# Memory keys by row blocks in two pairs of banks, with the squares of x, the cached values and the memory values moved

**Profiler page.** How to read it: one execution, slowest core, us unless ns; L and a number is a source line. 1 busy time by engine, 2 the same in 40 slices (tenths; PEclk the granted TensorE clock), 3 DMA queues, 4 the chain that set the end, 5 groups by cost and what they waited for, 6 DMA issues and landing times.

```text
span 1325.9 us, 27603 instructions
## 1 busy us (share of the span) xinstructions
PE 1319.6 (100%) x10156; PEld 1294.4 (98%) x10156; DVE 854.1 (64%) x1313; ACT 632.8 (48%) x921; POOL 113.7 (9%) x163
## 2 busy tenths in 40 slices
PE   9999999999999999999999999999999999999999
PEld 8999999989999999999999999999999999999999
DVE  7768888775666578656554666564656655556664
ACT  7765666688444466434332443333434333344332
POOL 0021001210523112000001000001000001000000
PEclk9999999999999999999999999999999999999999
DMA  9985445755847855765548645447654546754554
GB/s 382 327 249 183 149 146 184 218 168 191 317 156 209 298 179 191 285 206 165 168 161 316 205 157 175 161 165 281 234 173 157 174 159 249 274 160 156 175 166 159
DMA packets 77693, 272.74 MB, mean 206 GB/s; under 512 B 8604, under 2 KB 17644, under 8 KB 75952
## 3 DMA queue, kind: packets, MB, share of 16 engines
q1 hardware_dynamic: 59184, 215.51, 48.0%
q0 software_dynamic: 18304, 56.31, 12.9%
q10 hardware_dynamic: 144, 0.09, 0.0%
HBM read 259.12 MB, written 13.77 MB: 206 GB/s over the span
## 4 chain that ended last, share of the span: by engine, by line
PE 92%; DVE 3%; DMA 2%; ACT 2%; issue 1%; SPq 0%; DVEq 0%; ACTq 0%
PE g L552 87%; PE m L552 4%; DMA raw<-in_stream 2%; DVE wlo L1551 1%; ACT arena L1056 1%; DVE b_lo L1537 0%; ACT whi L1074 0%; DVE arena L1534 0%; DMA arena<-in_memT 0%; DVE arena L1537 0%; PE m L757 0%; PE m L812 0%; PE m L786 0%; DVE a_lo L1537 0%; ACT b_hi L1056 0%
## 5 line engine op out<-in xcount | busy, mean ns | idle before, releaser
L1551 DVE TENSOR_TENSOR wlo<-raw,whi 128x1024 fp32r<-128x1024 f32 x388 | 475.2, 1235 | 304.9 <-ACT whi L1074 288.3
L1074 ACT ACTIVATE whi<-raw 128x1024 fp32r<-128x1024 f32 x388 | 408.7, 1060 | 458.4 <-PE g L552 403.3
L552 PE MATMUL g<-a_hi,whi 128*128 128x288 f32 x1632 | 350.6, 297 | 0.0
L552 PE MATMUL g<-a_lo,whi 128*128 128x288 f32 x1632 | 347.2, 295 | 0.0
L552 PE MATMUL g<-a_hi,wlo 128*128 128x288 f32 x1632 | 346.3, 295 | 0.0
L552 PE MATMUL g<-b_lo,whi 128*128 128x288 f32 x1344 | 288.3, 295 | 0.0
L552 PE MATMUL g<-b_hi,whi 128*128 128x288 f32 x1344 | 288.2, 295 | 0.0
L552 PE MATMUL g<-b_hi,wlo 128*128 128x288 f32 x1344 | 287.0, 295 | 0.0
L552 PEld LDWEIGHTS g<-a_hi,whi 128*128 128x128 f32 x1632 | 260.4, 188 | 4.3 <-issue 3.4
L552 PEld LDWEIGHTS g<-a_lo,whi 128*128 128x128 f32 x1632 | 262.3, 188 | 0.0
L552 PEld LDWEIGHTS g<-a_hi,wlo 128*128 128x128 f32 x1632 | 260.6, 188 | 0.0
(11 more groups left out here) (193 smaller groups left out, 747.3 us busy)
## 6 DMA issues: line engine op xcount, KB each, us to landing
raw<-in_stream SPq DMA_DIRECT2D x388, 512.0 KB, 3.6
arena<-v_scratch POOLq DMA_DIRECT2D x8, 2048.0 KB, 12.5
arena<-in_state_C POOLq DMA_DIRECT2D x16, 512.0 KB, 8.9
arena<-in_kdT POOLq DMA_DIRECT2D x8, 512.0 KB, 9.8
arena<-in_cache_mem_v POOLq DMA_DIRECT2D x8, 512.0 KB, 9.4
out_s_C<-arena POOLq DMA_DIRECT2D x8, 512.0 KB, 4.1
arena<-in_xT SPq DMA_DIRECT2D x4, 576.0 KB, 8.8
arena<-in_memT SPq DMA_DIRECT2D x4, 512.0 KB, 7.1
```

The lines of the kernel that those rows point to most:

```text
L552: return pe.matmul(out, lhsT, rhs, start=start, stop=stop, skip_group_check=True)
L1074: act.activation(whi[:, s], raw[:, s], ACT.Copy).then_inc(sem["hi_done"], 1)
L1551: dve.tensor_tensor(wlo[:, s], raw[:, s], f32(whi[:, s]), SUB).then_inc(sem["chunk_split"], 1)
```

**Timings so far.**

| what the profile shows | |
|---|---|
| TensorE busy | 1319.6 us, 100% of the span |
| VectorE, ScalarE busy | 854.1 us (64%), 632.8 us (48%) |
| chain that ended last | TensorE 92% |
| granted TensorE clock | 1.00 in every stretch looked at |
| transfers, 5 to 46 us | 395 to 436 GB/s, busy share 0.99 to 1.07 |
| wlo of one chunk on VectorE, mean | 1235 ns |
| two preparations of a_hi on ScalarE | 1.09 us |
| stretch of the chain, from 77.52 us | 7.56 us for a stream chunk to land |

**Reference program.**

```python
def memory_kv(mem, norm_mem, wk, wv, k_norm):
    mn = rms_norm(mem, norm_mem)
    k = rms_norm((mn @ wk).reshape(B, N_MEM, X_HEADS, X_HD), k_norm)    # wk: 2048 x 512
    v = (mn @ wv).reshape(B, N_MEM, X_HEADS, X_HD)
    return k, v

h = rms_norm(x, p['norm_mix'])
proj = h @ p['w_in']                                                    # 2048 x 4360
...
a_out, new_k, new_v = swa_step(q_a, k_a, v_a, win_k, win_v, p['sinks'], rel_bias)   # cached window keys, values
...
x = x + cross_attend(rms_norm(x, p['norm_x']), mem_k, mem_v, p['wq_x'], p['q_norm_x'], p['wo_x'])
u = rms_norm(x, p['norm_ffn']) @ p['w_up']
x = x + jnp.square(jax.nn.relu(u)) @ p['w_down']
```

**Change tried.** The first 8 chunks are streamed by row blocks, the two column blocks of a row block one behind the other, and one column block adds up in banks M[2:4] instead of G; all four tiles are copied out in step 8. The preparations of the memory are spread over more steps, two to a step after the first, and those of x by three from step 4. The squares of x stand together in step 9, where the split of chunk 12 comes after them. The wait for the memory's preparations in the load queue moves behind chunk 10. The cached window values and the first two bias tiles are sent after the new window keys and values. The chunks of the memory values go through `first_chunk`, which multiplies whi before it waits for wlo.

```diff
+X_AT = 9
-    out = tiles(w["wk_x"][0], every, range(0, XW, CW))
+    out = []
+    for r in every:
+        out += tiles(w["wk_x"][0], (r,), range(0, XW, CW))
...
-                if j == 0:
+                if j == 2:
                     sp.wait_ge(sem["mem_hi"], 16)
                     sp.wait_ge(sem["mem_lo"], 16)
...
-        for kt in range(12, KT):
-            beside[0].append(("mem_prep", kt))
+        for kt in range(8, KT):
+            beside[kt // 2 - 4].append(("mem_prep", kt))
         for kt in range(KT):
-            beside[2 + kt // 2].append(("x_prep", kt))
+            beside[4 + (kt + 1) // 3].append(("x_prep", kt))
         for j in range(3):
-            beside[10 + j].append(("x_squares", j))
+            beside[X_AT].append(("x_squares", j))
...
-            def first_chunk(c, t, src, first, last, tokens, kt0, each):
+            def first_chunk(c, t, src, first, last, tokens, kt0, each, banks=None):
-                            g = G[(t + j) % GB]
+                            g = banks[j] if banks else G[(t + j) % GB]
...
-                pe.wait_ge(sem["swa_cache"], 32)
+                pe.wait_ge(sem["swa_cache"], 16)
...
             def dec_out():
+                pe.wait_ge(sem["swa_vals"], 16)
...
-                if g <= KVA:
-                    first_chunk(c, 2 * g, 1 if g < KVA else 0, c % 4 == 0, c % 4 == 3, g < KVA, CK * (c % 4), each)
+                if g < KVA:
+                    first_chunk(c, 2 * (c % 2), 1, c < 2, c >= 6, True, CK * (c // 2), ("mem_hi", "mem_lo"),
+                                banks=G[2:4] if c % 2 else M[2:4])
+                elif g == KVA:
+                    first_chunk(c, 2 * g, 0, c % 4 == 0, c % 4 == 3, False, CK * (c % 4), each, banks=G[0:2])
...
-                chunk(CH_MV + n, TL_MV + 2 * (n // 4), 1, n % 4 == 0, n % 4 == 3, True, kt0=CK * (n % 4))
+                first_chunk(CH_MV + n, TL_MV + 2 * (n // 4), 1, n % 4 == 0, n % 4 == 3, True, CK * (n % 4), None)
...
-                for kt in range(CK * c, CK * c + CK):
+                for kt in range(4 * (c > 0) + 2 * (c > 1), 4 + 2 * c):
                     mem_prep(kt)
...
             for c in range(4 * WOUT):
-                split(c + RING - 1)
+                if c != X_AT:
+                    split(c + RING - 1)
                 for what in beside[c]:
                     if what[0] in do:
                         do[what[0]](*what[1:])
+                if c == X_AT:
+                    split(c + RING - 1)
...
-                if c % 4 == 3 and c // 4 != KVA or c == 4 * KVA + 4:
-                    q = c // 4 if c % 4 == 3 else KVA
+                for q in (0, 1) if c == 4 * KVA else (KVA,) if c == 4 * KVA + 4 else (c // 4,) if c > 4 * KVA + 3 and c % 4 == 3 else ():
...
             move(kwT, ins["kwT"], sem["swa_cache"])
-            move(vcache, ins["cache_swa_v"][0].rearrange("b w k d -> w b (k d)"), sem["swa_cache"])
-            bias_load(0)
-            bias_load(1)
             pool.wait_ge(sem["act_once"], before["ktok_out"] + 2)
             pool.wait_ge(sem["dve_once"], before["vtok_out"] + 2)
             for tok, p_to, s_to in ((ktok, "p_swa_k", "s_swa_k"), (vtok, "p_swa_v", "s_swa_v")):
...
+            move(vcache, ins["cache_swa_v"][0].rearrange("b w k d -> w b (k d)"), sem["swa_vals"])
+            bias_load(0)
+            bias_load(1)
```

More of the change, by code:

```diff
@@ L205 @@
 conv_sig conv_y conv_y0 cp_dma cp_out cst_in par_in dve_once dve_step expo_ready ffn_hi ffn_lo h_fin hi_done
-kd_in km_in kw_ready c_out ms_sum rows_scr_out emx_out m_cp m_num m_hT m_hi m_kT m_lo num_act num_dve
+kd_in km_in kw_ready c_out ms_sum rows_scr_out swa_vals m_cp m_num m_hT m_hi m_kT m_lo num_act num_dve
 m_root m_s r_ready hn_ready h_ss n0_in qin_ready mem_hi mem_lo memkv_out mix_hi mix_lo o_gate pe_once pm_ready pn_out
@@ L581, in chunk @@
                 m.then_inc(sem["chunk_used"], 1)
-            def first_chunk(c, t, src, first, last, tokens, kt0, each):
+            def first_chunk(c, t, src, first, last, tokens, kt0, each, banks=None):
                 pe.wait_ge(sem["hi_done"], c + 1)
                 s = c % RING
-                if first and t + 1 >= GB:
+                if first and not banks:
                     pe.wait_ge(sem["tile_out"], t + 2 - GB)
@@ L2009, in _ @@
                         else:
-                            dve.wait_ge(sem["chunk_used"], 4 * q + 4)
-                        g, t = G[(2 * q + j) % GB], 2 * q + j
+                            dve.wait_ge(sem["chunk_used"], 4 * q + 4 if q else 4 * KVA - 1)
+                        g, t = G[(2 * q + j) % GB] if q else M[2 + j], 2 * q + j
                         if q < KVA:
```

**Predicted.** TensorE bounds the kernel; only its waits in the first 110 us can be won. About 0.9 us worse at chunk 13, 0.5 to 1.2 given back later: -0.3 to +0.4 us in sum, so 1327.0 us, range 1324.4 to 1328.6.

**Effect.** The edit hardly moved the run time (+0.27%).

The changed kernel took 1331.14 us, the median of 10 runs (1329.59 to 1332.01), against 1327.38 us before (10 runs, 1326.89 to 1328.03): a ratio of 1.0027, 95% interval 1.0017 to 1.0037. It is slower by 3.8 us, where 1327.0 was forecast.

A forecast was written before the change was run, and what follows sets the result against it.

The forecast's parts named there:

- Chunk 12's late start: At chunk 12, its split behind the squares on ScalarE: low half done at about 46 us, start 2 us later than 44.04.
- The squares' gain of 1.2 us: At the sum over x after the gate products: squares done together beside chunk 9 remove a wait of 1.21 us.
- the wait of 0.7 us for VectorE: Later TensorE wait, put at the end of a chain from a stream chunk held up 7.56 us behind the cached values.
- The memory keys' gain of 0.9 us: In chunks 1 to 3: row blocks remove the 0.24 us waits, about 2.82 us a chunk instead of 3.12, 0.9 in all.
- The cached values sent later: Behind chunk 13: sending them later should give back 0.5 to 1.2 us of TensorE's waits of 0.7 and 0.5 us.
- the memory values by halves win nothing: At the memory values' chunks: no gain from halves, since TensorE shows no wait there.

**Why the prediction was wrong.**

The main cause of the loss is that the split of chunk 12 was put behind the three squares of x on ScalarE: TensorE then waited 2.9 us for the low half of that chunk, and its clock fell to half behind the wait. With the split alone put back ahead of the squares, and everything else of the change kept, the kernel took 1327.81 us instead of 1331.14, and 1327.27 before: 3.3 of the 3.8 us are gone, and what is left lies within the interval of no change (ratio 0.9995 to 1.0013).

Chunk 12's late start was forecast. The prediction said that the squares (1.90, 1.90 and 0.62 us) would hold its split until its low half is done at about 46 us, 2.0 us later than the chunk's start of 44.04. In an execution of median time (1331.12 us) it started at 46.60, so 2.56 us later; the missing half microsecond is ScalarE's, which came to the split of chunk 11 not when the transfer landed (35.08) but at 35.54, because it now prepares three blocks of x in a step and works without a pause. Up to there the mechanism was right.

The step that failed is what was added to that wait. The forecast let it cost its own length, with no term for TensorE's clock, and balanced it with gains of which most did not come; the account at the start of chunk 13, in the execution of median time against the kernel before (the gates are the products that follow chunk 12), is

| term | forecast | measured |
|---|---|---|
| chunk 12 starts later (44.04 to 46.60) | +2.0 | +2.56 |
| chunk 12 to the gates (3.41 to 4.92) | 0 | +1.51 |
| gates to chunk 13 (3.16 to 2.42) | -1.2 | -0.74 |
| sum | +0.8 to +0.9 | +3.33 |
| behind chunk 13 | -0.5 to -1.2 | about +0.1 (span +3.4) |

- The clock is the term that was left out. After the wait of 2.90 us TensorE's granted clock stood at 0.50, its lower level (1.2 of 2.4 GHz), from about 47.0 to 50.5 us; two weight loads then came every 0.48 us instead of 0.265. In an execution of 1332.01 us it stood there to the end of the chunk and cost 2.55 us. With 20 unused matmuls put into the wait the clock stayed at 1.00 in all runs, chunk 12 took 3.38 us, and the kernel 1330.23 us: the two spans that were traced are 2.3 us shorter than those of the changed kernel, the medians only 0.9 us, with ranges that overlap (1329.2 to 1331.35 against 1329.59 to 1332.01). The changed kernel's own ten runs go the same way: the slowest (1332.01) has a mean clock of 0.997, seven (1330.76 to 1331.44) have 0.999, and the two fastest (1329.59 and 1330.21) have 1.000. That the fall lengthens chunk 12 is shown; how much it costs in the median run, between 0.9 and 1.5 us, is not settled, since the spread of the kernel with the matmuls in has an unexplained part. The Trainium skill, page "TensorE: Matmul & The Clock Gate", section "HAM oscillation — how this bites in real kernels", tells of a TensorE that waits for data and comes back at half clock. The trace of the execution of 1332.01 us agrees: 0.50 as work resumes, behind a wait of 2.93 us.

- The squares' gain of 1.2 us was sized wrong, and part of it was counted twice. It was read from the idle time of the weight loads ahead of their sum (1.21 us). TensorE's matmuls waited less for it in the kernel before:

```profile
50.30 0.72 PE L552 MATMUL m<-arena,cst 128*128 128x288 f32 x2 [0.70 <-DVE arena L1530]
```

In the changed kernel the matmuls show no wait there and the loads still 0.47 us, though the squares were ready long before: 0.74 us were won. The same 0.70 us is also the wait of 0.7 us for VectorE that the prediction gave to the chain behind the cached values. In a kernel that doesn't lose at chunk 12 the gain is nothing that can be measured: 1327.81 us with the squares together, 1327.73 with them beside chunks 10 to 12.

- The memory keys' gain of 0.9 us came: the waits of 0.24 us in chunks 1 to 3 are gone, and chunk 8 starts at 30.30 instead of 31.01, although the first chunk began 0.2 later. But it didn't last. A TensorE that came earlier to chunk 11 waited there: for the last preparations of x (0.66, 0.27, 0.39 and 0.26 us with the split put back), or in the changed kernel for the low halves behind the four copies (0.47 and 0.26 in one execution, 0.25 in another). ScalarE, VectorE and the transfers set the pace there, no longer TensorE.

- The cached values sent later were to give back 0.5 to 1.2 us. Of the two waits behind this sum the one of 0.7 us belongs to the squares (above), so 0.5 at most was to be had. One wait went (0.71 to 0.17 us of the weight loads, near 108 us), another grew (0.17 to 0.60, ahead of the sampled tokens' scores), so about 0.1 us was left. In the changed kernel the first is likely to have gone anyway: it went to 0.17 us too in a kernel that sends the values as before and is only 0.9 us later there. With the split put back, where TensorE comes to it on time, it also went to 0.17, but the second wait was 0.94: the later sending gave 0.5 us and took 0.8. In the execution of median time the chain ahead of the second wait goes back to a stream chunk that took 6.87 us to land, from 105.69 us; so the rows read as a hold-up that was moved to a later chunk, not removed.

- That the memory values by halves win nothing was not tested alone; but in the execution of median time the lag against the kernel before is 3.2 us both ahead of them (at 440 us) and behind them (at 506 us).

The same two parts, squares together and split behind them, put alone into the kernel before, cost 0.8 us (1328.05): TensorE waits 1.64 us there and keeps its clock at 1.00. So the other parts of the change made the loss larger. Of the 1.26 us by which the wait grew to 2.90, about 0.4 come from TensorE, which is done with chunk 11 earlier, and 0.9 from ScalarE, which starts the split of chunk 12 at 44.17 instead of 43.28: it begins the split of chunk 11 0.3 us later and has five preparations of x between the two (2.80 us) instead of four (2.23). The half clock came behind the longer wait alone.

**What to carry to other kernels.**

Work that is put ahead of a split delays a product that TensorE needs; count how long TensorE stands still, and look at the granted clock of the stretch behind it, because the wait may be paid a second time there. A gain of TensorE upstream is kept only if the engines that feed it are early too: follow each to the next chunk that it must deliver before adding the gain to the sum. And read what a wait is worth from the matmuls too, not from the weight loads alone: here the loads were idle for 1.21 us ahead of a product and the matmuls for 0.70, and 0.74 were won. Look up where in time a row of a table of waits stands before giving it to a term of the sum, or the same wait is counted twice.

**What the runs showed of the hardware.**

The fall of the clock doesn't keep to the wait: in one execution it came inside it (0.81 in the half microsecond from 45.5 us, work resumed at 46.85), in another only after TensorE had resumed (1.00 to 47.0 us, 0.55 behind, work resumed at 46.60), so that waits of 2.93 and 2.90 us cost 2.55 and 1.51 us more in the chunk behind them. The Trainium skill, page "TensorE: Matmul & The Clock Gate", section "Part 1: The HAM clock gate (the "warmup" mystery)", says that only two rates of this clock gate are seen in a trace, half and full. The stretches here agree: 0.50 and 1.00, with values between only where it changes.
